# Pooling projected with channels on partitions and summed by doubling on VectorE

## The diff under test

`pu` is computed with its channels on partitions: weights are the stationary side, and `hT_both` (high and low part side by side, 512 columns) the moving one; the low weights take the 256 columns of the high part. It goes to banks 4 to 7, where ScalarE copies the half that came from the low activations and VectorE adds the other. The band products go. VectorE forms the window sums by doubling along the row (shifts 1, 2, 4, 8, each on the groups that need it), scales the first elements where the window is not yet full, and subtracts the input; ScalarE and VectorE split the result. The mixing stands behind `qm`, no longer ahead of it. GpSimd writes the small scale table once at the start. The diff is cut to the parts that matter.

```diff
@@ -70,8 +70,8 @@
         block(kind)
+    block("qm")
     MIX.append(("mixing", None, None, 0))
-    block("qm")
     block("gate", (1, 0))
...
@@ -140,7 +140,11 @@
 _plan("mk", None, _step_of("mv", None, 1), act=START)
-_plan("pool", None, _step_of("va"))
+for levels, slot in (((1, 2), MIDDLE), ((3,), EARLY)):
+    TASKS.setdefault(("DVE", _step_of("va"), slot), []).append(("doubled", levels))
+TASKS.setdefault(("DVE", _step_of("va"), EARLY), []).append(("pooled", None))
+TASKS.setdefault(("ACT", _step_of("va", None, 1), EARLY), []).append(("pooled", None))
+TASKS.setdefault(("DVE", _step_of("qm"), START), []).append(("pooled_lo", None))
 _plan("qkT", 0, _step_of("gate", (1, 0), 1))
...
@@ -249,7 +253,9 @@
             memhT = [sb("memhT_hi", [P, KC, SEQ], F32R, early), sb("memhT_lo", [P, KC, SEQ], F32R, early)]
-        pool_in = sb("pool_in", [P, NT, BW])
+        pool_in = sb("pool_in", [P, 4, SEQ])
+        flat = [vals[:, FOX], qk[:, 1]]
+        sums_of = [a.rearrange("p t c -> p (t c)").rearrange("p (g n) -> p g n", g=4) for a in flat]
         forget = sb("forget", [P, NH, P + SEQ])
...
@@ -729,16 +737,6 @@
                     mm.then_inc(pv_ready.sem, 1)
-                elif stage == "pool":
-
-                    pe.wait_ge(taken_act.sem, taken_act.at(L, release("pu")))
-                    for g in range(4):
-                        out = bank[4 + g // 2][:, (g % 2) * SEQ:(g % 2 + 1) * SEQ]
-                        pe.matmul(out, pool_in[:, 0, g * P:(g + 1) * P], band[:, g, 0:SEQ], start=True, stop=False)
-                        mm = pe.matmul(out[:, P:SEQ], pool_in[:, 1, g * P:(g + 1) * P], band[:, g, SEQ:SEQ + P],
-                                       start=False, stop=True)
-                        if g % 2:
-                            mm.then_inc(split_ps.sem, 1)
                 elif stage == "zT":
...
@@ -778,6 +776,23 @@
                                 mm.then_inc(used.sem, 1)
+                    elif kind == "pu":
+
+                        for k in range(2):
+                            wait_unit(L, 2 * s + k)
+                            w = [unit_slot(part, s, k).rearrange("p (k g c) -> p k g c", k=2, g=4) for part in range(2)]
+                            first = 4 * half + 2 * k
+                            for kc in (first, first + 1):
+                                for g in range(4):
+                                    if kc == 0:
+
+                                        pe.wait_ge(h_ready.sem, h_ready.at(L, 4 + g + 1))
+                                    pe.matmul(bank[4 + g][:, :], w[0][:, kc - first, g, :], hT_both[:, kc, :, :], start=kc == 0, stop=False)
+                            for kc in (first, first + 1):
+                                for g in range(4):
+                                    mm = pe.matmul(bank[4 + g][:, 0:SEQ], w[1][:, kc - first, g, :], hT[0][:, kc, :],
+                                                   start=False, stop=kc == KC - 1)
+                            mm.then_inc(used.sem, 1)
                     elif kind == "mixing":
...
@@ -1051,8 +1063,10 @@
                     act.activation(pT[:, 0, :], bank[4][:, :], ACT.Copy).then_inc(pT_act.sem, 1)
-                elif stage == "pool":
-                    split(L, "pooled")
+                elif stage == "pooled":
+                    for i in range(2):
+                        act.wait_ge(pooled_ready.sem, pooled_ready.at(L, i + 1))
+                        act.activation(brT[1][0][:, i::2, :], sums_of[i][:, i::2, :], ACT.Copy).then_inc(split_hi.sem, 1)
                 elif stage == "values":
...
@@ -1087,9 +1101,11 @@
                         last.then_inc(taken_act.sem, 1)
+                    elif kind == "pu":
+                        act.activation(pool_in[:, :, :], psum[:, 4:8, SEQ:2 * SEQ], ACT.Copy).then_inc(taken_act.sem, 1)
                     elif kind in BY_ACT:
 
-                        dst = {"pu": pool_in, "mk": kmem}[kind] if kind in ("pu", "mk") else vals[:, {"mv": MEM, "va": MOBA, "vc": FOX}[kind]]
+                        dst = kmem if kind == "mk" else vals[:, {"mv": MEM, "va": MOBA, "vc": FOX}[kind]]
                         for t in range(NT):
...
@@ -1147,6 +1163,11 @@
         def _(pool):
+            for g, w in enumerate(WINDOWS):
+                for t in range(w - 1):
+                    pool.memset(growth[:, g, t:t + 1], w / (t + 1))
+                last = pool.memset(growth[:, g, w - 1:], 1.0)
+            last.then_inc(growth_ready, 1)
             for L in range(DEPTH):
...
@@ -1457,10 +1478,38 @@
                         .then_inc(split_lo.sem, 1)
-                elif stage == "pool":
-                    split(L, "pooled")
+                elif stage == "doubled":
+                    for level in arg:
+                        doubled(level)
+                elif stage == "pooled":
+                    if L == 0:
+                        dve.wait_ge(growth_ready, 1)
+                    for i in range(2):
+                        starts = sums_of[i][:, i::2, 0:WINDOWS[-1]]
+                        last = dve.tensor_tensor(starts, starts, growth[:, i::2, :], ALU.mult)
+                    link(last)
+                    for i in range(2):
+                        for g in (i, i + 2):
+                            own = sums_of[i][:, g, :]
+                            last = dve.scalar_tensor_tensor(own, own, 1.0 / WINDOWS[g], pool_in[:, g, :], ALU.mult, ALU.subtract)
+                        last.then_inc(pooled_ready.sem, 1)
+                elif stage == "pooled_lo":
+                    for i in range(2):
+                        at = 2 * SPLITS.index("pooled") + i + 1
+                        dve.wait_ge(split_hi.sem, split_hi.at(L, at))
+                        dve.wait_ge(pooled_ready.sem, pooled_ready.at(L, i + 1))
+                        dve.tensor_tensor(brT[1][1][:, i::2, :], sums_of[i][:, i::2, :], brT[1][0][:, i::2, :].bitcast(F32), ALU.subtract)\
+                            .then_inc(split_lo.sem, 1)
                 elif stage == "zT":
                     split(L, f"z{arg}")
+
+            def doubled(level):
+
+                shift = 1 << level
+                src = sums_of[(level - 1) % 2] if level else pool_in
+                dst = sums_of[level % 2]
+                dve.tensor_copy(dst[:, level:, 0:shift], src[:, level:, 0:shift])
+                link(dve.tensor_tensor(dst[:, level:, shift:], src[:, level:, shift:], src[:, level:, 0:SEQ - shift], ALU.add))
...
@@ -1482,6 +1531,11 @@
                     dve.tensor_scalar(negc, csum, -float(HD ** 0.5), None, ALU.mult).then_inc(negc_ready.sem, 1)
+                elif kind == "pu" and half == 1:
+                    dve.wait_ge(taken_act.sem, taken_act.at(L, release("pu")))
+                    dve.wait_ge(used.sem, used.at(L, 2 * s + 2))
+                    link(dve.tensor_tensor(pool_in[:, :, :], psum[:, 4:8, 0:SEQ], pool_in[:, :, :], ALU.add))
+                    doubled(0)
                 elif kind == "mixing":
```

More of the change, by code:

```diff
@@ L167 @@
 SPLITS = ["pooled", "mixed", "o0", "o1", "o2", "z0", "z1"]
-TURNED = ["pooled", "z0", "z1"]
+TURNED = ["z0", "z1"]
 NORMED = ["mk", "qm", "qa", "ka", "qc", "kc"]
@@ L190, in sb @@
             return scope.enter_context(nc.sbuf_tensor(name, shape, dt))
-        const = sb("const", [P, const_d.shape[1]])
+        const = sb("const", [P, P + SEQ])
         ident = const[:, 0:P]
         mask = const[:, P:P + SEQ]
-        band = const[:, P + SEQ:].rearrange("p (g c) -> p g c", g=4)
+        growth = sb("growth", [P, 4, WINDOWS[-1]])
         freq = sb("freq", [P, 8])
@@ L330, in build @@
         forget_ready = tally("forget_ready", NT)
+        growth_ready = ctx.enter_context(nc.semaphore("growth_ready"))
+        pooled_ready = tally("pooled_ready", 2)
         split_ps = tally("split_ps", 2 * len(TURNED))
@@ L812, in dense @@
                                     pe.wait_ge(memh_ready.sem, memh_ready.at(L, kc // 2 + 1))
-                                if kind == "pu" and kc % 2 == 0:
-                                    pe.wait_ge(h_ready.sem, h_ready.at(L, 4 + kc // 2 + 1))
                                 for t in range(NT):
@@ L843, in split_target @@
         def split_target(name):
-            return {"pooled": (brT[1], 4, 1.0), "z0": (brT[0], 4, 0.5), "z1": (brT[1], 0, 0.5)}[name]
+            return {"z0": (brT[0], 4, 0.5), "z1": (brT[1], 0, 0.5)}[name]
         def attended_parts(g):
@@ L1136, in _ @@
             ahead(0, -1)
-            act.dma_start(const[:, P:], const_d[:, P:]).then_inc(setup_loads, 16)
+            act.dma_start(const[:, P:], const_d[:, P:P + SEQ]).then_inc(setup_loads, 16)
             act.dma_start(freq[:, :], freq_d).then_inc(setup_loads, 16)
```

## The program it belongs to

```python
POOL_WINDOWS = (2, 4, 8, 16)
POOL_GROUP = 128
...
def multiscale_pool(u, pool_mix, pool_scale):
    b, s, _ = u.shape
    ug = u.reshape(b, s, len(POOL_WINDOWS), POOL_GROUP)
    csum = jnp.cumsum(ug.astype(jnp.float32), axis=1)
    t = jnp.arange(s)
    means = []
    for g, w in enumerate(POOL_WINDOWS):
        cg = csum[:, :, g]
        prev = jnp.pad(cg, ((0, 0), (w, 0), (0, 0)))[:, :s]
        cnt = jnp.minimum(t + 1, w).astype(jnp.float32)[None, :, None]
        means.append((cg - prev) / cnt)
    pooled = (jnp.stack(means, axis=2) - ug.astype(jnp.float32)).astype(u.dtype)
    mixed = jnp.einsum('bsgc,gce->bsge', pooled, pool_mix)
    return mixed.reshape(b, s, POOL_WIDTH) * pool_scale
```

## Baseline

| | us |
|---|---|
| median of 3 runs | 1371.13 (1370.95 to 1371.7) |
| the profiled execution, its own time | 1370.96 |
| its span in the trace | 1369.2 |
| TensorE busy | 1354.2 (99% of the span) |
| VectorE busy | 1012.4 (74%) |
| ScalarE busy | 752.0 (55%) |
| granted TensorE clock | 1.0 of full speed |

### Its profile

How to read it: one execution, slowest core, us unless ns; L and a number is a source line. 1 busy time by engine, 2 the same in 40 slices (tenths; PEclk the granted TensorE clock), 3 DMA queues, 4 the chain that set the end, 5 groups by cost and what they waited for, 6 DMA issues and landing times.

```text
span 1369.2 us, 19176 instructions
## 1 busy us (share of the span) xinstructions
PE 1354.2 (99%) x6976; PEld 1144.9 (84%) x6976; DVE 1012.4 (74%) x1617; ACT 752.0 (55%) x1253; POOL 5.0 (0%) x10
## 2 busy tenths in 40 slices
PE   7999999999999999999999999999999999999998
PEld 6888888888788888888888888888887888888887
DVE  6888666677877768886488884757698776788853
ACT  5665465546455456665366554545546554566542
POOL 0000000000000000000000000000000000000000
PEclk9999999999999999999999999999999999999999
DMA  9655645546454546555546555545554545365551
GB/s 318 210 184 188 212 154 192 186 136 217 155 183 131 180 138 214 193 191 196 203 142 197 193 194 197 191 154 156 183 200 154 171 163 184 128 205 194 193 207 62
DMA packets 159891, 248.14 MB, mean 181 GB/s; under 512 B 6336, under 2 KB 99792, under 8 KB 159824
## 3 DMA queue, kind: packets, MB, share of 16 engines
q1 hardware_dynamic: 158208, 242.83, 53.2%
q0 software_dynamic: 896, 3.16, 0.7%
q10 hardware_dynamic: 720, 1.25, 0.2%
HBM read 246.16 MB, written 1.06 MB: 181 GB/s over the span
## 4 chain that ended last, share of the span: by engine, by line
PE 94%; DVE 3%; DMA 1%; ACT 0%; issue 0%; DVEq 0%; ACTq 0%
PE psum L483 34%; PE psum L535 23%; PE psum L587 20%; PE psum L537 12%; DVE ring_lo L1175 1%; DMA raw<-in_w_ffn_in 1%; PE psum L668 1%; PE psum L698 1%; PE psum L680 1%; PE psum L719 1%; PE psum L685 1%; PE psum L729 1%; PE psum L514 0%; DMA gains<-gains_dram 0%; PE psum L705 0%
## 5 line engine op out<-in xcount | busy, mean ns | idle before, releaser
L1175 DVE TENSOR_TENSOR ring_lo<-raw,ring_hi 128x1024 fp32r<-128x1024 f32 x464 | 556.0, 1207 | 237.2 <-ACT ring_hi L875 230.8
L875 ACT ACTIVATE ring_hi<-raw 128x1024 fp32r<-128x1024 f32 x464 | 480.4, 1043 | 339.4 <-PE psum L483 224.9
L535 PE MATMUL psum<-hT,ring_hi 128*128 128x512 f32 x1408 | 338.2, 391 | 1.8 <-ACT ring_hi L875 1.5
L483 PE MATMUL psum<-ring_hi,hT 128*128 128x512 f32 x1024 | 327.5, 393 | 0.0
L535 PEld LDWEIGHTS psum<-hT,ring_hi 128*128 128x128 f32 x1408 | 258.1, 188 | 53.2 <-ACT ring_hi L875 2.3
L483 PEld LDWEIGHTS psum<-ring_hi,hT 128*128 128x128 f32 x1024 | 192.2, 188 | 41.6 <-issue 1.2
L483 PE MATMUL psum<-ring_lo,hT 128*128 128x512 f32 x512 | 199.5, 390 | 0.0
L537 PEld LDWEIGHTS psum<-hT,ring_lo 128*128 128x128 f32 x1408 | 180.7, 191 | 7.0
L537 PE MATMUL psum<-hT,ring_lo 128*128 128x256 f32 x1408 | 183.7, 283 | 0.0
L483 PEld LDWEIGHTS psum<-ring_lo,hT 128*128 128x128 f32 x512 | 96.2, 188 | 18.9
L587 PE MATMUL psum<-ring_hi,act_hi 128*128 128x512 f32 x352 | 109.8, 390 | 0.0
(11 more groups left out here) (165 smaller groups left out, 1127.7 us busy)
## 6 DMA issues: line engine op xcount, KB each, us to landing
raw<-in_w_ffn_in SPq DMA_DIRECT2D x86, 1024.0 KB, 5.1
raw<-in_w_in SPq DMA_DIRECT2D x64, 1024.0 KB, 5.1
raw<-in_w_ffn_out SPq DMA_DIRECT2D x44, 1024.0 KB, 4.9
raw<-in_w_branch SPq DMA_DIRECT2D x16, 1024.0 KB, 5.1
raw<-in_w_mem_kv SPq DMA_DIRECT2D x8, 1024.0 KB, 5.0
raw<-in_w_out SPq DMA_DIRECT2D x8, 1024.0 KB, 4.9
raw<-in_w_ffn_in SPq DMA_DIRECT2D x4, 512.0 KB, 7.8
forget<-negc_rows POOLq DMA_DIRECT2D x2, 1024.0 KB, 8.6
```

The source lines that it names most:

```text
L483: mm = pe.matmul(out, lhsT, rhs, start=first and n == 0, stop=last and n == 2)
L535: mm = pe.matmul(out[:, :], w[:, kc, :], hT_both[:, kc, :, :], start=kc == 0, stop=False)
L875: act.activation(unit_out(0, step, k), view, ACT.Copy).then_inc(hi_done.sem, 1)
L1175: dve.tensor_tensor(unit_out(1, step, k), view, unit_out(0, step, k).bitcast(F32), ALU.subtract)\
```

## On the chip

About level: a run takes 0.15% less time than it did.

| | before | after |
|---|---|---|
| median, us | 1371.13 | 1369.08 (1368.92 to 1370.42) |
| profiled execution, its own time / span, us | 1370.96 / 1369.2 | 1369.08 / 1367.3 |
| TensorE busy, us | 1354.2 | 1350.9 |
| VectorE busy, us | 1012.4 | 1023.6 |
| ScalarE busy, us | 752.0 | 752.1 |

The ratio of the times is 0.9985 (95% interval 0.9979 to 0.9992): 2.05 us less, inside the forecast range.

What follows compares the result with a forecast made beforehand. TensorE, busy in 99% of the span, was taken as the bound. Per layer -2.53 - 0.1 + 0.25 + 1.35 = -1.03 us, -2.1 us in all, gives 1369.0 us, range 1366.9 to 1370.9.

Steps and rivals of the forecast that it cites:

- The band products go: Band products in each layer: removing them saves TensorE 2.53 us, plus 0.1 us for the cold start behind them.
- The projection with channels on partitions grows by 0.25 us: Block `pu`: 32 matmuls of 512 and 32 of 256 replace 48 of 512, about 10.9 to 11.15 us.
- VectorE's adds fit into `va` and `qm`: Four half blocks: VectorE gains some 6 us of adds a layer and has room for them, with no wait expected.
- the slower end that was feared: Low parts for `qm`: the added VectorE chain delays them, each layer waits over 4 us, about 1373 us; slower given 0.05.
- A wait behind the normalization of `qm`: First gate block's second half: its low part comes 8.2 us after `qm`'s end, wanted after 6.87; about 1.35 us a layer.

## Afterwards

### Why the prediction came out right, and where a step of it did not

The main cause of the measured outcome: without the band products TensorE has 2.53 us less to do in each layer, and most of that is given back in a new wait of TensorE, 1.70 us per layer in all, for weights that VectorE splits too late since the mixing was moved behind `qm`. A smaller load of constants at the start saves another 0.6 to 0.7 us once. The sum forecast was -2.1 us and -2.05 us were measured, but two terms were off and made up for each other: the wait cost 0.35 us more in each layer, and the saving at the start was not in the sum. That the total came so near is luck.

- **The band products go: right.** They took TensorE 2.53 us per layer, and 0.1 us of slower products behind them. They ran in plain float32: 384 columns of one group in about 0.63 us, 1.65 ns a column, where the split products of 256 columns take 0.12 us, 0.47 ns a column. That is 3.5 times as much per column. The Trainium skill ("FP8 and Floating Point Precision", TensorE Precision Notes) says that true FP32 makes four passes through the array; the traces of this case agree nearly.
- **The projection with channels on partitions grows by 0.25 us: right.** 48 products of 512 columns took 10.88 us (steps of 0.2267 us), the 32 of 512 and 32 of 256 take 11.14 us.
- **VectorE's adds fit into `va` and `qm`: right.** VectorE is busy 11.2 us longer over the two layers, and TensorE has no gap from the new projection to the mixing. So the slower end that was feared, low parts for `qm` that come over 4 us late in each layer, did not come.
- **A wait behind the normalization of `qm`: right in place and cause, too small in size.** The forecast was 1.35 us per layer: the low part ready 8.2 us behind `qm`'s end, wanted after 6.87 us. The trace shows 1.38 us idle, near the forecast, but the idle time is not the cost. From the last product ahead of the wait to the first behind it 1.77 us pass where 0.23 are usual, 1.54 us more. The first part of the miss lies in the 8.2 us: from the start of the mixing (254.00) to the end of the wait (262.44) it is 8.44 us. The forecast had the low part ahead of the normalization start 1.1 us behind `qm`; counted from starts it is 1.35 us (254.00 to 255.35), and about 1.4 us in the kernel before, where `qm` starts at 247.52, takes 10.88 us, and the low part starts at 259.78. The second part was not in the sum: the first products behind the wait are slower (0.33 us to the next start), and the half block there takes 5.60 us (262.44 to 268.04) in place of 5.44. Together the wait costs 1.70 us. Two runs agree with that, measured over the stretch from the first product with the memory keys to the transposes of `qm`, 71.62 us in the kernel before and 70.97 in the changed one. With those low parts formed inside the normalization it shrinks by 1.71 us in each layer; with the move alone in the old kernel, and no doubling, it grows by 1.70 us (71.62 to 73.32) and the kernel takes 1374.48 us. So the rewritten stretch gave 0.65 us a layer, where 1.03 were forecast: this is the step that was mis-sized.
- **Not foreseen: the start.** The bands, 0.79 MB and most of a table of constants, were loaded beside the first weights. With the whole table loaded again the changed kernel takes 1369.79 us, 0.71 us more, and ScalarE's wait for the same weights is 3.15 us in place of 1.31. The Trainium skill ("DMA: Bandwidth & Descriptors", Queues, rings and completion order) says that each DMA engine takes turns between the queues that have work, packet by packet; the traces agree so far as the constants, on a queue of their own, delayed the weights on another.

Undoing the move does not win the loss back: with the mixing ahead of `qm` again the kernel takes 1368.85 us, since TensorE then stands 1.21 us per layer (1.47 us of cost) for the pooled sums, which come later from VectorE than they did from the band products. Most of the loss is one of order: with the same work and the low parts earlier the kernel takes 1366.58 us, 4.5 us below the kernel before. There the next limit shows: VectorE forms four low parts in a row behind the mixing, and the scores start 0.25 us later, measured from the transposes.

### What to carry to other kernels

When a step is moved in a list with a fixed lookahead in steps, ask how long the step lasts that now stands between producer and consumer: the mixing, a step of 1.43 us, takes a place in the lookahead as a half block of 5.44 us does, and a serial chain of 4.7 us on VectorE (the normalization of `qm`), which makes the weights' low parts, then became a wait. Price a wait from start to start, not by the idle time that the profile gives, and ask of every constant that a change removes when it was loaded, and beside what. If the producing engine does not lack time but order, putting the urgent piece inside the long chain can be worth more than moving the step: here 2.50 us against 0.23 in the median time.

### What the runs showed of the hardware that was not expected

In two of the profiled executions the granted clock of TensorE fell near the start: in that of the changed kernel with the low parts formed inside the normalization of `qm`, and in that with the mixing put back ahead of `qm`. The lines give stretch, length, busy us (instructions) of TensorE, weight loads, VectorE, ScalarE and GpSimd, granted clock, DMA share and GB/s; first the kernel before, then the low parts inside the normalization:

```profile
12.00:14.00 2.00, 0.97 (x4) 0.83 (x5) 2.00 (x5) 2.00 (x6) 0.00 (x0) 1.00 1.14 308
14.00:17.00 3.00, 3.00 (x18) 2.53 (x18) 2.26 (x6) 2.10 (x4) 0.00 (x0) 1.00 1.10 347
```

```profile
12.00:14.00 2.00, 0.91 (x3) 0.76 (x4) 2.00 (x5) 2.00 (x5) 0.00 (x0) 0.89 1.14 309
14.00:17.00 3.00, 3.00 (x12) 2.72 (x12) 2.26 (x6) 2.15 (x4) 0.00 (x0) 0.51 1.10 348
17.00:20.00 3.00, 3.00 (x18) 2.62 (x18) 2.69 (x12) 0.88 (x2) 0.00 (x0) 1.00 1.15 348
```

From 14 to 17 us the clock was about half, the 1.2 GHz level, and TensorE did 12 products where it does 18. Ahead of it TensorE had stood for 1.20 us; in the kernel before it had stood for 1.21 us at the same place, and the clock stayed at 1.00, so the wait alone does not decide it. The memory keys started at 198.56 us in that execution, 1.49 us later than in the changed kernel, and its own time was 1367.87 us against a median of 1366.58. This is why the experiments are compared above by medians and by stretches between marks; the start is compared only between executions whose clock stayed at 1.00 there (the kernel before, the changed one, and the one with all constants loaded).
